# Two-block layer on one core: order of work in the front stage, and banks released one by one

### Which function is being tuned?

```python
def first_block(x, c, ...):
    mod = (c_act @ w_ada[l] + b_ada[l])[:, None, :]
    sh1, sc1, ga1, sh2, sc2, ga2 = jnp.split(mod, 6, axis=-1)
    h = rmsnorm(x, ln1_pre[l]) * (1.0 + sc1) + sh1
    proj = h @ w_in[l]                       # 1024 -> 2816
    q_a, k_a, v_a, q_h, f_h, i_h, g_h = jnp.split(proj, offsets, axis=-1)
    attn = rmsnorm(swa_sink_alibi(q_a, k_a, v_a, attn_sinks[l]), attn_out_norm[l])
    hg = hgrn2(q_h, f_h, i_h, lb_all[l])     # gated linear recurrence, chunks of 32
    hg = rmsnorm(hg, ...) * jax.nn.silu(g_h)
    mix = jnp.concatenate([attn, hg], axis=-1) @ w_out[l]
    x = x + ga1 * rmsnorm(mix, ln1_post[l])
    h = rmsnorm(x, ln2_pre[l]) * (1.0 + sc2) + sh2
    y = hierarchical_moe(h, ...)             # router: best group of 4, best two of its 8 experts
    return x + ga2 * rmsnorm(y, ln2_post[l])
```

### What does the change do?

In TensorE's list of a step, and so in the rotation of banks, the fourth projection (g3) comes ahead of the turnings of the second norm's rows. In VectorE's list the choice of experts comes ahead of the mean of the first norm, and the gate work `forget` ahead of the copy of the turned rows. The two copies of the mixed rows, and the two halves of the copy of the second norm's turned rows, each raise the semaphore, so that each releases its own bank.

```diff
--- before.py
+++ after.py
@@ -191,8 +191,8 @@
         order += [("in", m)] * (m is not None)
         order += [("g2", p)] * (p is not None)
         order += [("kv0", m), ("kv1", m), ("kv2", m), ("kv3", m)] * (m is not None)
+        order += [("g3", p)] * (p is not None)
         order += [("ht0", t), ("ht1", t)] * (t is not None)
-        order += [("g3", p)] * (p is not None)
         order += [("oh", m)] * (m is not None)
         order += [("g4", p)] * (p is not None)
         order += [("g5", p)] * (p is not None)
@@ -287,8 +287,8 @@
 
         def reader(kind):
 
-            if kind[:2] == "xt":
-                return read["xt"], lambda b: 2 * b + int(kind[2]) + 1
+            if kind[:2] in ("xt", "mt", "ht"):
+                return read[kind[:2]], lambda b: 2 * b + int(kind[2]) + 1
             if kind[:2] == "kv":
                 return read["kv"], lambda b: NCH * b + int(kind[2]) + 1
             name = {"cum0": "cum", "cum1": "cum", "dec": "cum", "w0": "w", "w1": "w"}.get(kind, kind if kind in read else kind[:2])
@@ -530,7 +530,7 @@
                     mm.then_inc(done["mt"], 1)
 
                 def out_product(b, n):
-                    pe.wait_ge(read["mt"], b + 1)
+                    pe.wait_ge(read["mt"], 2 * b + 2)
                     if b == 0:
                         pe.wait_ge(wout_loaded, 16)
                     to = take(f"w{n}", b)
@@ -547,7 +547,7 @@
                     mm.then_inc(done["ht"], 1)
 
                 def router(b):
-                    pe.wait_ge(read["ht"], b + 1)
+                    pe.wait_ge(read["ht"], 2 * b + 2)
                     to = take("rt", b)
                     for k in range(KD):
                         mm = nc.tensor.matmul(to[:, 0:NG + NE], h2T[:, k, :], wr[:, k, :], start=(k == 0), stop=(k == KD - 1))
@@ -647,12 +647,13 @@
                         pv(m, 2)
                         kv(m)
                         tp(m, 3)
-                    if t is not None:
-                        turn_h2(t)
                     if p is not None:
                         project(p, 3)
                     if m is not None:
                         pv(m, 3)
+                    if t is not None:
+                        turn_h2(t)
+                    if m is not None:
                         hgrn_out(m)
                     if p is not None:
                         project(p, 4)
@@ -918,8 +919,7 @@
                     if b:
                         v.wait_ge(done["w1"], b)
                     for n in range(2):
-                        last = V.tensor_copy(mixT[:, 4 * n:4 * n + 4, :], ring(f"mt{n}", b)[:, :].rearrange("p (k t) -> p k t", k=4))
-                    last.then_inc(read["mt"], 1)
+                        V.tensor_copy(mixT[:, 4 * n:4 * n + 4, :], ring(f"mt{n}", b)[:, :].rearrange("p (k t) -> p k t", k=4)).then_inc(read["mt"], 1)
 
                 def mean_out(b):
                     v.wait_ge(ssw, b + 1)
@@ -984,7 +984,8 @@
                     for k in range(KD):
                         last = V.tensor_scalar(h2T[:, k, :], ring(f"ht{k // 4}", b)[:, (k % 4) * P:(k % 4 + 1) * P],
                                                g.scale[:, 1, k:k + 1], g.shift[:, 1, k:k + 1], ALU.mult, ALU.add)
-                    last.then_inc(read["ht"], 1)
+                        if k % 4 == 3:
+                            last.then_inc(read["ht"], 1)
 
                 def means(b):
                     v.wait_ge(ssa, b + 1)
@@ -1158,10 +1159,10 @@
                     if m is not None:
                         causal(m)
                         rowmax(m, 3)
+                    if t:
+                        choose(t - 1)
                     if s + 2 < NB:
                         mean1(s + 2)
-                    if t:
-                        choose(t - 1)
                     if s == -1:
                         ada(0)
                         ada(1)
@@ -1172,10 +1173,10 @@
                         silu_q(p)
                     if m is not None:
                         update(m)
+                    if p is not None:
+                        forget(p)
                     if t is not None:
                         h2_turned(t)
-                    if p is not None:
-                        forget(p)
                     if s == 0:
                         ada(10)
                         ada(11)
```

### Where does the old version spend its time?

How to read it: one execution, slowest core, us unless ns; L and a number is a source line. 1 busy time by engine, 2 the same in 40 slices (tenths; PEclk the granted TensorE clock), 3 DMA queues, 4 the chain that set the end, 5 groups by cost and what they waited for, 6 DMA issues and landing times. The chain is left out here.

```text
span 4518.8 us, 65650 instructions
## 1 busy us (share of the span) xinstructions
PE 4149.8 (92%) x23325; PEld 2786.7 (62%) x23325; DVE 2474.0 (55%) x6022; ACT 1786.7 (40%) x3531; POOL 1045.3 (23%) x966
## 2 busy tenths in 40 slices
PE   7899999999985999979979999999878989998998
PEld 5656656565652333325536478888757868777665
DVE  4544444434344333326559967778946655556665
ACT  1233333333320111113347668785247767661000
POOL 0011010110103555542142034444622121000000
PEclk9899999999996999989989999999889989999999
DMA  9765555556424868646563454544543242113331
GB/s 291 238 198 160 188 162 180 170 158 178 141 79 179 335 230 307 223 174 208 164 186 101 145 154 133 148 127 129 167 140 83 67 110 66 54 59 119 119 115 61
DMA packets 661941, 705.64 MB, mean 156 GB/s; under 512 B 195928, under 2 KB 514608, under 8 KB 648688
## 3 DMA queue, kind: packets, MB, share of 16 engines
q1 hardware_dynamic: 570192, 495.68, 36.4%
q0 software_dynamic: 63696, 185.05, 12.0%
q10 hardware_dynamic: 27728, 20.71, 1.4%
HBM read 770.36 MB, written 135.36 MB: 200 GB/s over the span
## 5 line engine op out<-in xcount | busy, mean ns | idle before, releaser
L430 PE MATMUL f_ring<-f_win,f_hT 128*128 128x512 f32 x1024 | 462.1, 607 | 16.2 <-issue 8.9
L430 PEld LDWEIGHTS f_ring<-f_win,f_hT 128*128 128x128 f32 x1024 | 194.5, 194 | 255.0 <-issue 242.1
L1370 PE MATMUL e_ph<-e_gateup,e_rowsT 128*64 128x512 f32 x1536 | 344.0, 601 | 6.7 <-DVE e_rowsT L1537 5.0
L2212 ACT ACTIVATE l_rank<-l_score,l_trial 128x2048 bf16<-128x2048 f32 (+1 forms) x186 | 296.4, 1593 | 29.1 <-DVEq L2312 14.9
L2773 DVE CUSTOM_DVE_ANT_0 sparse_scores<-sparse_s,sparse_pen 128x512 f32<-128x512 f32 (+3 forms) x320 | 182.8, 609 | 181.3 <-PE sparse_s L126 164.0
L2156 PE MATMUL l_dot<-l_xT,l_w 128*128 128x256 f32 x1152 | 263.7, 385 | 17.1 <-ACT l_dot L2230 13.9
L2104 PE MATMUL l_unit<-l_xT,l_w 128*128 128x512 f32 x512 | 247.9, 604 | 32.6 <-DMA l_xT<-mid_xn3T 28.4
L363 POOL TENSOR_TENSOR f_small<-f_small,f_half 128x1 f32<-128x1 f32 (+1 forms) x80 | 51.5, 643 | 916.1 <-DVE f_small L991 353.7
L2156 PEld LDWEIGHTS l_dot<-l_xT,l_w 128*128 128x128 f32 x1152 | 222.0, 193 | 49.9 <-ACT l_dot L2230 15.5
L1370 PEld LDWEIGHTS e_ph<-e_gateup,e_rowsT 128*64 128x64 f32 x1536 | 109.0, 138 | 205.8 <-issue 200.6
L538 PE MATMUL f_ring<-f_wout,f_trio 128*128 128x512 f32 x512 | 226.5, 601 | 1.4 <-DVE f_trio L921 1.4
(11 more groups left out here) (491 smaller groups left out, 9000.4 us busy)
## 6 DMA issues: line engine op xcount, KB each, us to landing
f_win<-in_w_in SPq DMA_DIRECT2D x64, 2048.0 KB, 8.1
l_w<-in_w_in SPq DMA_DIRECT2D x144, 512.0 KB, 3.9
f_win<-in_w_in SPq DMA_DIRECT2D x128, 256.0 KB, 5.0
mid_ys<-e_out SPq DMA_DIRECT2D x48, 512.0 KB
f_wout<-in_w_ada SPq DMA_DIRECT2D x20, 1024.0 KB, 11.9
f_win<-in_w_in SPq DMA_DIRECT2D x16, 1024.0 KB, 6.9
mid_gzT<-l_out SPq DMA_DIRECT2D x64, 256.0 KB, 3.7
o_gates<-mid_gzT SPq DMA_DIRECT2D x16, 1024.0 KB, 9.1
```

What stands on the lines that cost most here:

```text
L430: mm = nc.tensor.matmul(to[:, :], hT[:, k, :], w[:, k, :], start=(k == 0), stop=(k == KD - 1))
L1370: mm = nc.tensor.matmul(ph[lane_cols(lane), t % 2, :], xT[:, k, lane_cols(lane)], wgu[:, stream(t, lane), :, k, :], start=(k == 0), stop=( ...
L2212: last = nc.scalar.activation(unread_by_act[:, 0:WIDE[b]], score(b), ACT.Sign, bias=of_block(trial, b).bitcast(F32), scale=-1.0, accum_out ...
```

### How long did it take before?

| | us |
|---|---|
| time, median of 3 runs (lowest, highest) | 4521.18 (4520.98, 4524.31) |
| the profiled execution's own time | 4520.57 |
| its span, first to last instruction | 4518.8 |
| TensorE (PE) busy in the span | 4149.8 (92%) |
| VectorE (DVE), ScalarE (ACT) busy | 2474.0 (55%), 1786.7 (40%) |
| mean granted TensorE clock | 0.960 |
| 580 to 850 us: PE, DVE, ACT busy of 270 | 258.03, 113.04, 89.44 |
| usual length of one 512-column projection (16 matmul records) | 7.13 |
| a 2 MB weight load, issue to landing, median | 8.1 |

### What was predicted before the run?

TensorE was taken to set the pace in the front, so only its waits could be won: 4521 - 30 (waits) - 5 (slower running behind waits) = 4486 us, range 4470 to 4506.

### Faster or slower?

The kernel now needs 1.1% less time.

The changed kernel takes 4471.16 us (median of 4 runs, 4466.58 to 4476.36), the kernel before 4521.08 us beside it (4517.13 to 4524.31). The ratio is 0.9885, with a 95% interval of 0.9872 to 0.9898: about 52 us faster, where 35 us had been forecast.

The account below looks back on a forecast made before the run.

Parts of the forecast that it names:

- 30 of waits: TensorE's waits in some 14 full front steps: those the change touches would shrink by together 30 us.
- 5 of clock: TensorE sometimes runs slower behind waits, one fourth projection 8.61 us instead of 7.13; fewer pauses give back some 5 us.
- three waits: Before the state products, 14 us off; before turnings and fourth projection, 9 to 10; before the sums of logs, 6.
- about 1 us a step: Choice of experts fills VectorE's 2.39 us idling for the mean; q product about 1 us earlier, 14 us off.
- a pause of 0.65 us stays: Fourth projection takes the first bank the update frees; some 0.65 us of waiting stays, 9 to 10 us off.
- 0.45 us of 0.6: Before the sums of logs, single release takes this per step, 6 us off; third product then meets first norm's bank.
- weight loads of 8.1 us: Projections only 1 to 2 us behind their 2 MB loads; could cost 2.5 us and more a step: 4525 us; slower 0.03.
- ScalarE's sigmoid late behind the norm: Sigmoid freeing the fourth projection's bank before the fifth; late, costs 2.5 us and more a step: 4525 us; slower 0.03.

### Why the direction was right and the gain too small in the forecast

**The main cause.** TensorE is the limit of this front, and the change takes its pauses away: the recorded pauses in the 14 full steps fall from 51.4 to 18.5 us, 32.9 of the 50.6 us by which these steps became shorter (1102.1 to 1051.5). Another 9.2 us are matmuls that no longer run at a lowered clock, and the remaining 8.5 us are neither: 5.7 of them stand around the pauses without being recorded as waiting (below), and for some 3 us no place was found. On balance nothing came from the rest of the kernel: the span shrank by the same 50.6 us. The forecast of 35 us less was 30 of waits and 5 of clock; the step that failed is its sum of recorded waits, which put the cost of a break beyond its wait at nothing.

**The waits: right.** The forecast took 30 us from three waits and 33 came. For the choice of experts it said about 1 us a step, until TensorE's own order limits it: the pause before the state products went from 1.60 to 0.67 us, and with this part alone a step without slow matmuls went from 77.37 to 76.44 us. The q product now waits 1.55 us for ScalarE's sigmoid, and the sigmoid 2.06 us for TensorE's third projection, so the limit is the one that was named. For the fourth projection, moved in front of the turnings, it said that a pause of 0.65 us stays: 0.65 was measured, 14 times. For the single release of the mixed halves it said 0.45 us of 0.6: with and without it, the step is 74.33 and 74.83 us, so 0.50.

**The term that was missing: each break costs more than its wait.** The forecast added up recorded waits only. From the turning of the last attention probabilities to the end of projection and turnings, in a step without slow matmuls, TensorE needed 10.70 us before (787.02 to 797.72). After, with the turnings behind the projection, it needs 8.28 + 0.87 = 9.15 (686.53 to 694.81 and 695.65 to 696.52). Of these 1.55 us the recorded waits account for 0.74 + 0.50 + 0.55 - 0.65 = 1.14. The other 0.41 us go with the breaks: the turnings in two pieces were recorded with 0.63 + 0.66 us, in one piece with 1.04, which is 0.25 of it. Over 14 steps 0.41 is 5.7 us. Of the eight kernels that were measured (before, after, and six with a part of the change), the four with the new order all show 1023.7 to 1024.3 us of work besides pauses and slow matmuls; the four in the old order show 1030.0 to 1037.4.

**The term that was mis-sized: the clock.** The forecast gave 5 us for slow passages and 9 came. Before, in 7 of the 14 steps, the matmuls behind the state products ran slowly; one fourth projection took 8.61 us instead of 7.13, and the granted clock of such a stretch was 0.74 in this window of the kernel before, 941 to 954 us (window, its length, busy time of PE, PEld, DVE, ACT and POOL with the number of instructions, granted clock, DMA share, GB/s):

```profile
941.00:954.00 13.00, 12.60 (x61) 6.62 (x54) 7.13 (x24) 1.63 (x2) 0.00 (x0) 0.74 0.37 141
```

Single matmuls of the turnings took 421 to 473 ns there, against 272 in a step without a slow stretch. After, no step has such a stretch; what slow time is left, 8.6 us, stands mostly at the first step and at the step with the last gate. A stretch like this one costs about 1.5 us net (the tenth and eleventh step took 78.86 and 78.85 us against 77.37 without), because during it VectorE catches up and some waits vanish: the pauses of such a step sum to 2.5 us instead of 4.0.

**What lets the clock fall.** Two different things, each of which a part of the change takes away. This is read from the traces after the runs; no run was made to test it. In the kernel before, the clock falls at the long pause of 1.6 to 2.8 us in front of the state products, before any of the small pauses behind them has begun. Its tenth step, first TensorE's lines, then the columns as in the last fence; the clock goes from its level of 2.4 GHz (1.00) to that of 1.2 GHz (0.50) at 941.7 us:

```profile
940.66 1.19 PE L507 MATMUL f_ring<-f_hgrn,f_exps 32*128 32x128 f32 x32 [1.60 <-DVE f_hgrn L878]
941.78 1.11 PE L469 MATMUL f_turned<-square,f_probs 128*128 128x128 f32 x4
943.17 2.24 PE L546 MATMUL f_ring<-square,f_trio 128*128 128x128 f32 x8 [0.27 <-DVE f_state L964]
```

```profile
936.00:941.60 5.60, 4.00 (x46) 2.69 (x44) 3.54 (x15) 0.80 (x2) 0.83 (x2) 1.00 0.83 281
942.00:948.00 6.00, 5.60 (x15) 3.10 (x15) 5.56 (x20) 1.63 (x2) 0.00 (x0) 0.50 0.63 240
```

The same holds in all kernels that keep the long pause: 33 falls around the state products (7 before, 8 with the new order alone, 12 with the single release alone, 6 with all but the choice), each between 1.2 us ahead of the end of the long pause and 1.6 us behind it. Not every long pause brings one: before, 12 of the 14 steps have it (1.3 us or more), and 7 have a fall. Where the pause is down to 0.67 us and the old order is kept, three small pauses remain (0.74, 0.49 and 0.56 us, within 3.1 us). There the clock falls about 5 us behind the pause of 0.67 us, within 0.6 us of the end of the third small one: four times with the choice alone, six times with choice and single release, and once in the fourteenth step with the single release alone. The kernel with the choice alone, whose third small pause ends at 704.16 us:

```profile
699.00:704.40 5.40, 3.28 (x45) 2.51 (x46) 3.75 (x14) 1.63 (x2) 0.00 (x0) 1.00 0.99 303
704.50:707.50 3.00, 3.00 (x4) 1.01 (x3) 2.83 (x11) 0.00 (x0) 0.00 (x0) 0.50 1.04 408
```

With both parts, two pauses of 0.67 and 0.65 us are left and no fall comes behind the state products, and this held also when a pause of 0.6 us was put back 45 us earlier in the step. The Trainium skill, "TensorE: Matmul & The Clock Gate", section "A second HAM failure mode: psum-queue depth-cycling", describes a case like the second: short idle times between groups of matmuls that cycle through PSUM banks let the clock swing between its two levels. The traces here agree, with pauses of 0.49 to 0.74 us.

**The parts do not add up, and this is the clock too.** In the 14 profiled steps the choice alone is worth 17.0 us, the order 18.1, and the single release alone costs 4.5: together 30.6, and the whole is 50.6. In steps without slow stretches they do add up: 77.37 - 76.44 = 0.93 and 77.37 - 75.76 = 1.61 give 2.54, and with both parts the step is 74.83, shorter by 2.54. The surplus of the whole lies in the slow stretches, which go only when both have gone, the long pause and the row of three small ones. The single release alone, with 0.6 us of pause less in each step, had ratio 1.0 (0.999 to 1.0009), for it had slow stretches in 13 steps instead of 7.

**What the forecast feared did not come.** It named weight loads of 8.1 us that would arrive late, and ScalarE's sigmoid late behind the norm. No wait of TensorE for a load, nor for ScalarE's sigmoid of the fourth projection, is recorded in these steps after the change.

**Still open.** Why, with the same pauses, one step has a slow stretch and the next has none is not settled. With choice and single release but the old order they came in every second step (77.6 and 75.9 us alternating), with the single release alone in every one of the regular steps (78.4 to 78.7 us). This looks like a matter of how the length of the step falls against something that recurs by itself, and the falls themselves speak for it: with the new order alone the clock fell at 310.9, 389.4, 467.9 and 546.4 us, each time 78.5 us later, though these steps were 77.9, 78.0 and 79.9 us long; in the kernel before it fell at 941.7, 1020.2, 1098.7 and 1177.2, again 78.5 apart. The Trainium skill, "TensorE: Matmul & The Clock Gate", section "What's actually happening", says that the gate judges activity in windows that run freely of the program. The distances would fit that, but no run here shifted the steps without changing their pauses, so it was not tested. Nor do the runs show why the single release alone has more slow stretches than the kernel before.

### What carries over to other kernels?

Where one engine is the limit, sum its recorded waits by what ends them, then ask of each whether other work of that engine can stand in the gap: moving one 7 us product ahead of two short results hid three pauses behind one. Here moving 4.7 us of a second engine's work into a time of which it waited 2.4 us anyway took 0.93 us off each step. When single matmuls run slowly, look up where the granted clock falls and which pause ends there: there can be more than one kind, and here the slow stretches went only when both had gone. Removing another pause gained nothing while the clock still fell, so judge the parts of such a change together as well as singly.

### What the chip showed that was not expected

- Removing a pause of 0.6 us in each step made the 14 steps no shorter (1106.6 against 1102.1 us), since matmuls at the lower clock came in 13 steps instead of 7; the time that groups of matmuls lost by running slowly rose from 17.8 to 34.8 us.
- A lowered clock hides waits. In the kernel of the last item the recorded pauses in 14 steps fell by 17.0 us and the time stayed the same; 8.2 us were the pause that had been removed, and 8.8 us were other waits, ahead of the turnings and the fourth projection, that slow matmuls now covered. A total of waits is comparable only between stretches with the same granted clock.
- Steps with the same work and the same pauses, one behind the other in one kernel, can alternate strictly between slow and full speed (77.6 and 75.9 us).
- The clock also fell where no pause of TensorE is recorded. After the change it was 1.00 from 553.0 to 559.8 us and 0.50 from 560.0 to 566.0; TensorE had just begun 16 products of a single column each (L575, 558.84 to 561.46). Five of the eight kernels show a fall at or just behind these products, the kernel before does not.
